# Gated linear attention: a head's summed decays are copied one head ahead into two buffers, and VectorE's differences read the copy alone

## The diff under test

`cb` becomes two buffers; the second lies in the area of `w_lo`, which is idle in this stage. TensorE sums the next head's decays at step 4 instead of 8, and waits only until ScalarE has made the first factor of the present head. ScalarE copies them after its work of step 6, so for head 0 alone ahead of the loop. VectorE's differences wait for that copy and take both operands from it; before, the larger operand came from the PSUM banks. The number and the size of all operations stay the same.

```diff
-        cb = sb("cb", [P, 2 * (TOK + 8)], at=LN0 + 3 * K4)
+        cb = [sb(f"cb{i}", [P, 2 * (TOK + 8)], at=o) for i, o in enumerate((LN0 + 3 * K4, WH0 + 4 * K4))]
+        c_sums = lambda h: cb[h % 2][:, 0:2 * (TOK + 7)].rearrange("p (d c) -> p d c", d=2)[:, :, 0:TOK]
+        c_refs = lambda h: cb[h % 2][:].rearrange("p (d c) -> p d c", d=2)[:, :, 0:TOK]
...
+                def sums_copied(h):
+
+                    eng.wait_ge(cum_ready, h + 1)
+                    eng.activation(c_sums(h), both, ACT.Copy).then_inc(cb_ready, 1)
+                    for d in range(2):
+                        end = bank[2 + d].rearrange("p (t n) -> p t n", t=TT)[:, :, (P - 1) * (1 - d)]
+                        eng.activation(cel[:, d, h, :], end, ACT.Exp, scale=1.0 / C_TAU)
+
+                sums_copied(0)
...
                         if step == 0:
-                            eng.wait_ge(cum_ready, h + 1)
-                            copies = cb[:, 0:2 * (TOK + 7)].rearrange("p (d c) -> p d c", d=2)[:, :, 0:TOK]
-                            eng.activation(copies, both, ACT.Copy)
-                            for d in range(2):
-                                end = bank[2 + d].rearrange("p (t n) -> p t n", t=TT)[:, :, (P - 1) * (1 - d)]
-                                eng.activation(cel[:, d, h, :], end, ACT.Exp, scale=1.0 / C_TAU)
                             factor_free(M)
                             eng.activation(F[:], both, ACT.Exp, scale=1.0 / C_TAU).then_inc(f_ready, 1)
...
+                        if step == 6 and h + 1 < C_HEADS:
+                            sums_copied(h + 1)
...
-                    if step == C_STEPS - 2 and h + 1 < C_HEADS:
-                        eng.wait_ge(dx_ready, (C_FACTORS - 1) * (h + 1))
+                    if step == 4 and h + 1 < C_HEADS:
+                        eng.wait_ge(f_ready, C_FACTORS * h + 1)
                         cumulate(h + 1)
...
                         if step == 1:
-                            eng.wait_ge(f_ready, C_FACTORS * h + 1)
+                            eng.wait_ge(cb_ready, h + 1)
...
                             for d in range(2):
-                                end = tiles(cb[:, d * (TOK + 7):d * (TOK + 7) + TOK])[:, :, (P - 1) * (1 - d)].unsqueeze(2)
-                                ins = eng.tensor_tensor(tiles(X[:, d]), end.to_broadcast([P, TT, P]), tiles(bank[2 + d]), ALU.subtract)
+                                sums = tiles(c_sums(h)[:, d])
+                                end = sums[:, :, (P - 1) * (1 - d)].unsqueeze(2)
+                                ins = eng.tensor_tensor(tiles(X[:, d]), end.to_broadcast([P, TT, P]), sums, ALU.subtract)
                         else:
...
-                            ref = cb[:].rearrange("p (d c) -> p d c", d=2)[:, :, 0:TOK].rearrange("p d (n m) -> p d n m", m=2 * b)[:, :, :, b - 1]
-                            ins = eng.tensor_tensor(pair(X[:]), pair(both), ref.unsqueeze(3).to_broadcast([P, 2, TOK // (2 * b), 2 * b]),
+                            ref = pair(c_refs(h))[:, :, :, b - 1]
+                            ins = eng.tensor_tensor(pair(X[:]), pair(c_sums(h)), ref.unsqueeze(3).to_broadcast([P, 2, TOK // (2 * b), 2 * b]),
                                                     ALU.subtract)
```

More of the change, by code:

```diff
@@ L437, in build @@
         cum_ready = sem("cumulated_ready")
+        cb_ready = sem("cumulated_copied")
         dx_ready = sem("exponents_ready")
@@ L2483, in state_update @@
                                                  ALU.mult, ALU.add).then_inc(st_upd, 1)
-                both = banks[:, 2:4, :]
                 for N in range(C_STAGES + C_STEPS + 4):
```

## What the kernel has to compute

```python
q = heads(f[..., :dk_all], C_KEY_DIM) * (C_KEY_DIM ** -0.5)
k = heads(f[..., dk_all:2 * dk_all], C_KEY_DIM)
log_a = jax.nn.log_sigmoid(logit) / C_GATE_TAU
...
bcum = jnp.cumsum(la, axis=-2)
def step(s, inp):
    qi, ki, vi, bi = inp
    rel = jnp.exp(jnp.where(tri, bi[:, :, :, None, :] - bi[:, :, None, :, :], -jnp.inf))
    a = jnp.einsum('bhid,bhjd,bhijd->bhij', qi, ki, rel)
    bl = bi[:, :, -1:, :]
    o = (qi * jnp.exp(bi)) @ s + a @ vi
    s = jnp.exp(bl)[:, :, 0, :, None] * s + jnp.einsum('bhjd,bhje->bhde', ki * jnp.exp(bl - bi), vi)
    return s, o
```

## Baseline

| | |
|---|---|
| time, median of 3 runs | 2655.36 us (2650.93 to 2656.78) |
| the profiled execution's own time | 2652.73 us |
| its span | 2650.6 us |
| PE / PEld busy | 2499.9 us (94%) / 2047.4 us (77%) |
| DVE / ACT / POOL busy | 1163.4 / 751.9 / 1583.5 us |
| this mixer's loop over heads | about 1702.8 to 1803 us of the span |
| in its stretch 1728 to 1752 us: PE, DVE, ACT, POOL busy | 18.26, 16.63, 13.70, 21.79 of 24.00 us |

### One profiled run, no edit

One profiled execution on the slowest core, in us unless ns is written; L12 is line 12 of the kernel. 1 busy time (PEld: TensorE's weight loads), 2 busy tenths in 40 slices (PEclk: granted clock), 3 DMA queues, 4 the chain that ended last, 5 costly groups with the idle time before them and its releaser, 6 DMA issues.

```text
span 2650.6 us, 43681 instructions
## 1 busy us (share of the span) xinstructions
PE 2499.9 (94%) x15985; PEld 2047.4 (77%) x15985; DVE 1163.4 (44%) x2120; ACT 751.9 (28%) x1539; POOL 1583.5 (60%) x1567
## 2 busy tenths in 40 slices
PE   6999999999999799999999999878999999989997
PEld 4767788887688698778888757866788887678997
DVE  2384411223469677541222330265422223575555
ACT  2263311111541444231111124152311101363332
POOL 2545577775558222457777555685577775655663
PEclk9999999999999899999999999999999999999999
DMA  7345332244523100242224542202432344503552
GB/s 250 113 161 183 109 104 95 96 158 159 177 65 96 32 2 2 95 145 95 95 95 159 174 162 80 64 1 104 136 95 95 99 157 173 193 31 96 185 176 99
DMA packets 217162, 305.07 MB, mean 115 GB/s; under 512 B 7331, under 2 KB 155550, under 8 KB 217023
## 3 DMA queue, kind: packets, MB, share of 16 engines
q1 hardware_dynamic: 190095, 249.66, 28.6%
q10 hardware_dynamic: 26928, 53.48, 5.6%
HBM read 302.07 MB, written 1.05 MB: 114 GB/s over the span
## 4 chain that ended last, share of the span: by engine, by line
PE 79%; DVE 12%; ACT 3%; POOL 3%; issue 2%; DMA 1%; SPq 1%; DVEq 0%; ACTq 0%; POOLq 0%; PEldq 0%
PE bank L1225 42%; PE bank L1934 13%; PE bank L1276 3%; PE bank L1240 2%; PE bank L1965 2%; PE bank L1713 2%; PE bank L1260 2%; PE bank L1763 2%; PE bank L1757 1%; POOL cqf L725 1%; PE bank L1355 1%; PE bank L1331 1%; DVE ast L2130 1%; DVE ztmp L2203 1%; DVE ztmp L2187 1%
## 5 line engine op out<-in xcount | busy, mean ns | idle before, releaser
L656 POOL TENSOR_TENSOR w_lo<-w_raw,w_hi 128x512 fp32r<-128x512 f32 x652 | 856.3, 1313 | 93.7 <-POOL w_hi L653 72.0
L653 POOL TENSOR_SCALAR w_hi<-w_raw 128x512 fp32r<-128x512 f32 x652 | 427.8, 656 | 617.3 <-PE bank L1225 381.7
L1225 PE MATMUL bank<-u_lo,w_hi 128*128 128x512 f32 (+1 forms) x2048 | 758.5, 370 | 10.0 <-DVE u_lo L2051 6.8
L1225 PE MATMUL bank<-u_hi,w_hi 128*128 128x512 f32 (+1 forms) x2048 | 751.6, 367 | 0.0
L1225 PE MATMUL bank<-u_hi,w_lo 128*128 128x512 f32 (+1 forms) x2048 | 751.4, 367 | 0.0
L1225 PEld LDWEIGHTS bank<-u_lo,w_hi 128*128 128x128 f32 x2048 | 389.1, 190 | 90.6 <-issue 18.9
L1225 PEld LDWEIGHTS bank<-u_hi,w_hi 128*128 128x128 f32 x2048 | 388.9, 190 | 63.1
L1225 PEld LDWEIGHTS bank<-u_hi,w_lo 128*128 128x128 f32 x2048 | 389.2, 190 | 61.0
L1934 PE MATMUL bank<-gs_lo,w_hi 128*128 128x512 f32 (+1 forms) x576 | 209.2, 363 | 1.9 <-POOL w_lo L656 1.8
L1934 PE MATMUL bank<-gs_hi,w_lo 128*128 128x512 f32 (+1 forms) x576 | 208.8, 363 | 0.0
L1934 PE MATMUL bank<-gs_hi,w_hi 128*128 128x512 f32 (+1 forms) x576 | 208.8, 363 | 0.0
(11 more groups left out here) (350 smaller groups left out, 3755.4 us busy)
## 6 DMA issues: line engine op xcount, KB each, us to landing
w_raw<-in_ffn_w_up SPq DMA_DIRECT2D x88, 1024.0 KB, 5.1
w_raw<-in_ffn_w_down SPq DMA_DIRECT2D x44, 1024.0 KB, 4.9
ada_area<-in_ada_w ACTq DMA_DIRECT2D x39, 1024.0 KB, 15.4
ada_w<-in_ada_w SPq DMA_DIRECT2D x28, 1024.0 KB, 5.2
w_raw<-in_gdn_w_in SPq DMA_DIRECT2D x16, 1024.0 KB, 5.8
w_raw<-in_attn_w_qkv SPq DMA_DIRECT2D x12, 1024.0 KB, 7.9
ada_w<-in_ada_w ACTq DMA_DIRECT2D x12, 1024.0 KB, 6.7
w_raw<-in_gla_w_in SPq DMA_DIRECT2D x12, 1024.0 KB, 5.4
```

The lines of the kernel that those rows point to most:

```text
L653: eng.tensor_scalar(w_hi[:, q, :], src, 1.0, 0.0, ALU.mult, ALU.add).then_inc(pool.own, pool.step())
L656: eng.tensor_tensor(w_lo[:, q, :], src, w_hi[:, q, :].bitcast(F32), ALU.subtract).then_inc(w_split, 1)
L1225: mm = eng.matmul(bank[banks[m]][:, T], w[:, q, c:c + P], v[:, k, T], start=(k == 0 and n == 0), stop=(k == KT - 1 and n == 2))
```

## Measured

Slower: a run takes 1.0% more time than it did.

The changed kernel takes 2682.32 us (median of 4 runs, 2675.28 to 2683.04) against 2653.14 us (2648.19 to 2656.78, 4 runs) before: a ratio of 1.0105, 95% interval 1.008 to 1.013. It is 29 us slower, close to the predicted 2681.

The account below looks back on a forecast made before the run. The prediction took GpSimd to bound the kernel where the change acts. Differences with both operands in SBUF add 35.6 us, less 9 us of waits, that is +26.6 us; forecast 2681 us, range 2664 to 2693.

Parts of the forecast that it names:

- the two terms: In the factor steps: 35.6 us added by differences with both operands in SBUF, less 9 us of removed GpSimd waits.
- The mechanism: In the factor steps, differences with both operands in SBUF take turns with GpSimd's products, about 1.1 us per 1024 elements.
- The cost of the shared reading: GpSimd loses about 1.1 us to each of 28 long differences and 0.6 us to each of eight halves: 35.6 us.
- two effects: First differences partly fall before GpSimd is loaded; longer differences delay ScalarE a little more; taken to cancel roughly.
- 9 us of GpSimd's waits: GpSimd's waits at new heads and for third factors: nearly all can go, about 9 us at most.
- the sign: Whole kernel: slower, chance 0.89, against faster 0.07 and same 0.04.

## Looking back

### Why the prediction was right: the two terms, each too large, cancel in their errors

**The main cause.** In the loop over the heads GpSimd's 72 products bound the kernel: of 98.0 us before, the engine was busy for 89.1. The changed kernel lets VectorE's 36 differences read both operands from SBUF, and such an operation and a GpSimd product take turns: the later one stands until the other is done, so the products' mean rose from 1.27 to 1.58 us. With nothing changed but that operand the kernel went from 2652.15 to 2679.52 us and its loop from 98.0 to 125.9 us; with the whole change but a VectorE operation of the same size that reads one operand (the subtraction left out), it took 2655.66 us and the loop 96.7 us. The changed kernel itself took 2682.32 us, its loop 124.6 us.

The Trainium skill, page "SBUF — State Buffer", section "Who interferes with whom", states this as a rule: a VectorE instruction with two SBUF inputs contends with a GpSimd instruction that reads SBUF, the second to come stands still until the first is done, and a reduction on this chip never contends. The trace agrees in all three: a product of 1.27 us took 2.25 us behind a difference, a difference of 1.22 us took 2.07 us behind a product, and a reduction over the same 1024 elements took 1.21 us and left the products at 1.28 us.

**The mechanism was foreseen from the trace of the kernel before.** It had a meeting of the same kind in another stage: there a VectorE operation with two SBUF operands ended 1.08 us after the GpSimd product that it had met, and GpSimd's next operation ended only after it. In the loop itself, with one operand in PSUM, every long difference took between 1.19 and 1.22 us while GpSimd was busy. Both readings were needed: one for what happens with two operands in SBUF, and one to show that it did not happen yet in this loop.

**The cost of the shared reading was put too high.** The prediction added nearly the full length of every difference, 28 x 1.1 + 8 x 0.6 = 35.6 us, and let two effects cancel: some differences fall where GpSimd is not loaded, and longer differences delay ScalarE. Measured is 28.0 us, twice: the operand alone lengthened the loop by 28.0 us, and taking the second operand away from the changed kernel shortened it by 28.0 us. That is 0.87 us for a long difference, with a short one counted as half; with four of a head's seven levels freed of the second operand it was 0.84. The two effects did not cancel. Against the kernel with one operand, GpSimd's busy time in the loop rose by 22.0 us (89.1 to 111.1), since only 26 of its 72 products stood, mostly for about 1.0 us behind a long difference (2.25 less 1.27) and 0.4 us behind a short one; ten of the 36 differences ran, at least for their last part, before the first product or while GpSimd waited for a factor, and stretched no product. The lateness of differences gave a part back: the waits rose by 5.9 us (7.6 to 13.5).

**Most of the waits were not gained.** The prediction took off 9 us of GpSimd's waits, all of them, on the ground that three factor buffers and an early copy let ScalarE run ahead. This is the step that failed in its mechanism. The waits at the heads' starts, 2.8 us, did go. But the new order with one operand gave back only 1.3 us of loop (98.0 to 96.7), because of the 8.8 us of waits 7.6 us stayed or came up elsewhere. VectorE works in its program's order, and its difference for a head's third factor stood behind a mask that waited for TensorE. With one operand and the difference moved ahead of the mask only 0.3 us of waits were left, the loop took 89.3 us and the kernel 2646.20 us. In the changed kernel the waits even grew, from 8.8 to 13.5 us: a difference that is held up by a product makes the exponentials late. In head 2 GpSimd's wait for the third factor was 2.52 us, behind a difference of 2.07 us, and 1.13 us in the kernel with one operand.

**The sum.** Predicted: 35.6 - 9 = +26.6 us. Measured in the loop: 28.0 - 1.3 = +26.7 us. The same total can be read off GpSimd alone: its busy time in the loop rose from 89.1 to 111.1 us and its waits by 4.7 us. Each term was wrong by about 8 us in its size, and the errors cancelled; that the time fell so near the forecast is in this respect luck, while the sign and the cause were not. The forecast of 2681 is 1 us below the prediction's own sum (2655.36 + 26.6 = 2682.0). The medians differ by 29.2 us, 2.5 more than the loop. This rest isn't explained: the two profiled executions, taken by themselves, are 22.6 us apart in their spans. Over the profiled executions of the six kernels, what is left of the span outside the loop is between 2548.6 and 2556.1 us, so it varies by several us, and an effect of the loop is read more safely from the loop than from the total.

**What stays open.** TensorE's granted clock, as a mean over the loop, was 0.93 of full speed before, 0.85 after, and 0.79 with nothing but the operand changed; it went down as the loop grew longer. TensorE's matmuls of the levels took 297, 312 and 336 ns in these three. GpSimd's waits name ScalarE each time, and no run here separates what the clock adds to them, by way of masks that wait for TensorE. Nor was the difference moved ahead of the mask in a kernel that subtracts from PSUM, so whether that order is a gain for a kernel that keeps the subtraction is not shown.

### What to carry to other kernels

Before moving a VectorE operand from PSUM to SBUF to free a bank or an order, look whether GpSimd is the busy engine of that stage: with both operands in SBUF, each such operation can stop GpSimd for most of its own length (here 0.87 us of 1.2 on the mean), and it is held up itself. A subtraction with one operand in PSUM, and a reduction with its one operand in SBUF, did not lengthen the products here (1.27 and 1.28 us). Views of waits don't show the loss, since the time for which an engine stands is recorded as busy; the mean of one instruction does. And a buffer that lets work start earlier is worth only as much as the order of the engine that does the work allows; look what stands in front of it in that engine's own program.

### What the runs showed that had not been expected

The early copy was worth 1.3 us of loop and, after it, the order of two blocks in VectorE's program 7.3 us (96.7 to 89.3), although no operation became shorter. And the cost of taking turns was the same number, 28.0 us, with the old order and with the new one, although its parts differed: with the old order the busy time rose by 25.0 us and the waits by 2.9 us (8.8 to 11.7), with the new one by 22.0 and 5.9 us. That the two totals agree so closely is an observation of one profiled execution each.
